# Attention rows and the first output-weight rows loaded in the recurrent core, twelve output-projection products between its last scan steps

**Profile.** The page is one execution under the profiler, slowest core; times in us unless marked ns, Lnnn a source line. Parts: engine busy times, 40 slices in busy tenths (PEclk is TensorE's granted clock), DMA queues, the critical chain, the costliest instruction groups (busy, mean ns, idle before and its releaser), DMA issues. The chain is left out here.

```text
span 2729.8 us, 34745 instructions
## 1 busy us (share of the span) xinstructions
PE 2492.3 (91%) x13968; PEld 1388.3 (51%) x13968; DVE 721.3 (26%) x1328; ACT 446.8 (16%) x881; POOL 136.4 (5%) x180
## 2 busy tenths in 40 slices
PE   7999999999998978887999877999998999899996
PEld 4656765555555757776445545333343443333332
DVE  1044902121212745554301213021111121111112
ACT  2021013323323322221002220000000000000001
POOL 0000003001110022210000000000000000000000
PEclk9999999999998999997999977999999999999998
DMA  5612353777782211011442123999998999999995
GB/s 171 180 62 86 107 162 101 258 258 262 251 281 101 77 32 21 6 27 43 165 179 99 62 90 145 403 409 405 405 404 362 389 405 391 368 381 405 404 420 236
DMA packets 198790, 615.17 MB, mean 225 GB/s; under 512 B 37566, under 2 KB 113149, under 8 KB 147501
## 3 DMA queue, kind: packets, MB, share of 16 engines
q1 hardware_dynamic: 186045, 572.78, 54.8%
q0 software_dynamic: 10272, 35.96, 4.0%
q10 hardware_dynamic: 2320, 4.23, 0.4%
HBM read 600.66 MB, written 15.01 MB: 226 GB/s over the span
## 5 line engine op out<-in xcount | busy, mean ns | idle before, releaser
L360 PE MATMUL bank<-ht,w 128*128 128x320 f32 (+1 forms) x1888 | 565.1, 441 | 3.7 <-PEq L237 2.6
L2582 PE MATMUL bank<-wexp,fr 128*64 128x512 f32 x2048 | 449.6, 597 | 11.9 <-issue 10.4
L360 PEld LDWEIGHTS bank<-ht,w 128*128 128x128 f32 (+1 forms) x1888 | 341.5, 192 | 140.2 <-issue 29.1
L2582 PEld LDWEIGHTS bank<-wexp,fr 128*64 128x64 f32 x2048 | 146.8, 138 | 299.6 <-issue 298.4
L2635 PE MATMUL bank<-wexp,ut 128*64 128x512 f32 x1024 | 223.5, 594 | 11.5 <-ACT ut L2545 11.0
L2500 DVE TENSOR_TENSOR x<-x,bank 128x512 f32<-128x512 f32 x160 | 110.0, 688 | 390.9 <-PE bank L2594 382.9
L2635 PEld LDWEIGHTS bank<-wexp,ut 128*64 128x64 f32 x1024 | 72.0, 137 | 152.7 <-issue 136.5
L2562 PE MATMUL bank<-oh,hn 128*128 128x256 f32 x512 | 129.4, 396 | 8.1 <-DVE oh L2486 6.8
L1183 PE MATMUL bank<-work,fr 128*128 128x512 f32 x256 | 116.2, 613 | 7.0 <-DMA work<-in_w_out 6.0
L2594 PE MATMUL bank<-ys,sg 128*128 128x512 f32 x256 | 115.8, 606 | 2.0 <-ACT sg L2535 2.0
L2562 PEld LDWEIGHTS bank<-oh,hn 128*128 128x128 f32 x512 | 93.1, 192 | 46.3 <-issue 27.3
(11 more groups left out here) (425 smaller groups left out, 2474.3 us busy)
## 6 DMA issues: line engine op xcount, KB each, us to landing
wexp<-in_w_e SPq DMA_DIRECT2D x384, 1024.0 KB, 11.9
w<-in_w_in SPq DMA_DIRECT2D x29, 2048.0 KB, 8.8
work<-in_cache_k SPq DMA_DIRECT2D x64, 512.0 KB, 5.5
x<-in_cache_v POOLq DMA_DIRECT2D x64, 512.0 KB, 5.5
work<-in_w_out SPq DMA_DIRECT2D x4, 2048.0 KB, 19.6
work<-in_w_out SPq DMA_DIRECT2D x2, 4096.0 KB, 13.3
work<-in_w_cq SPq DMA_DIRECT2D x1, 4096.0 KB, 13.6
ckk<-in_cache_mem_k SPq DMA_DIRECT2D x8, 512.0 KB, 7.7
```

The source lines that it names most:

```text
L360: ins = e.matmul(self.bank[self.bank_no[n]][:width, 0:TOK], self.w[:, c % 2, k, j:j + width], self.ht[:, k, :], start=(k == 0), stop=(k == ...
L2582: ins = e.matmul(half(bank[u // 4], a_), xg[buf][:, kk, P * h + SLOTS * a_:P * h + SLOTS * a_ + SLOTS], w[:, u % RING, a_, DE * k:DE * k + ...
```

**Starting point.**

| what | value |
|---|---|
| median of 3 runs | 2739.01 us (2732.66 to 2741.14) |
| the profiled execution's own time | 2731.44 us, span 2729.8 us |
| TensorE busy | 2492.3 us, 91% of the span |
| granted TensorE clock, mean of the span | 0.956 |
| 1257 to 1288 us, last scan steps and the barrier | TensorE busy 16.45 of 31.00 us, clock 0.59, DMA share 0.03 |
| 1288 to 1330 us, most of `rwkv_finish` | TensorE busy 35.69 of 42.00 us, clock 0.86, DMA share 0.86 |
| 1330 to 1345 us, its last early products | TensorE busy 15.00 of 15.00 us, clock 0.89, DMA share 0.00 |
| 1345 to 1460 us, `mix_out` products | TensorE busy 111.64 of 115.00 us, clock 1.00, DMA share 0.41 |

**Task.**

```python
def step(S, inp):                      # the recurrent scan, token by token
    r_t, k_t, v_t, kk_t, a_t, w_t = inp
    sa = jnp.einsum('bhij,bhj->bhi', S, -kk_t)
    S = S * w_t[:, :, None, :] + sa[..., None] * (kk_t * a_t)[:, :, None, :] + v_t[..., None] * k_t[:, :, None, :]
    return S, jnp.einsum('bhij,bhj->bhi', S, r_t)
...
mu = jnp.mean(y, -1, keepdims=True)    # per head
var = jnp.mean(jnp.square(y - mu), -1, keepdims=True)
y = ((y - mu) * lax.rsqrt(var + GN_EPS)).reshape(B, T, RW_WIDTH) * ln_g + ln_b
out = (y + bonus.reshape(B, T, RW_WIDTH)) * g
...
x = x + jnp.concatenate([rw_out, at_out], axis=-1) @ w_out      # rows 0 to 1023: recurrent, 1024 to 2047: attention
```

**Change tried.** The load of the attention rows moves from the finish to the end of the core, once the core has read `kk` from that place for the last time. The load of the attention half of weight chunk 0 moves there too, once the last batched products are done; since only the upper half of `work` is free then, the two chunks swap places in `work` (`1 - c` for `c`), and so do the tiles that later stages lay over them. Twelve of the forty early products are issued in the core, four each behind the serial steps at places 9, 11 and 13 (the fifth, sixth and seventh of the last eight). The counts of early products between the finish's own sums go from 14, 8 and 18 to 8, 6 and 14.

```diff
@@ -803,6 +803,11 @@
                         sp.wait_ge(si_turned, n - 1)
                     sp.dma_start(si[:, n % 2, :, :], I["state_wkv"][0, b, 8 * hg:8 * hg + 8].rearrange("h i j -> i h j")).then_inc(si_in[n % 2], 16)
                     n += 1
+            nq = len(list(quads()))
+            sp.wait_ge(ab_made, 6 * nq)
+            sp.dma_start(fr[:, 8:16, :], ao_d).then_inc(R["s_ao"], 16)
+            sp.wait_ge(qy_made, nq)
+            load_high_rows(sp, I, R, 0)
@@ -1169,12 +1174,34 @@
                 ins.then_inc(qy_made, 1)
                 for place in places(ti, q, 7):
                     chain(gi, place)
+            e.wait_ge(map_read, 2 * NGR)
             for place in range(16):
                 chain(NGR, place)
+                if place in (9, 11, 13):
+                    early_products(e, bank, fr, R, 2 * (place - 9), 4)
 
 
 MIX_EARLY = 5
+MIX_IN_CORE = 12
 MIX_BANK = [0, 1, 2, 3, 7, 1, 2, 3, 0, 1, 2, 3]
+
+
+def load_high_rows(sp, I, R, c):
+    src = I["w_out"][0].rearrange("(kt p) n -> p kt n", p=P)[:, KT // 2:, CH * c:CH * c + CH]
+    sp.dma_start(view(R["wf"], 0, 2, KT, CH)[:, 1 - c, KT // 2:, :], src).then_inc(R["s_whigh"][c], 16)
+
+
+def early_products(e, bank, fr, R, at, count):
+    w = view(R["wf"], 0, 2, KT, CH)
+    for i in range(at, at + count):
+        n, k = divmod(i, KT // 2)
+        k += KT // 2
+        c, t = divmod(n, 3)
+        if i == 0:
+            e.wait_ge(R["s_ao"], 16)
+        if k == KT // 2:
+            e.wait_ge(R["s_whigh"][c], 16)
+        mix_product(e, bank[MIX_BANK[n]], fr, w[:, 1 - c, k, :], k, t, k == KT // 2, False)
...
         @block.sync
         def _(sp):
             sp.dma_start(heads[:, :], C["c_heads"]).then_inc(s_c, 16)
-            sp.dma_start(fr[:, 8:16, :], ao_d).then_inc(s_ao, 16)
-            for c in range(2):
-                src = I["w_out"][0].rearrange("(kt p) n -> p kt n", p=P)[:, :, CH * c:CH * c + CH]
-                sp.dma_start(w[:, c, KT // 2:, :], src[:, KT // 2:, :]).then_inc(R["s_whigh"][c], 16)
+            load_high_rows(sp, I, R, 1)
             for t, (t0, m) in enumerate(TILES):
                 src = I["x_prompt"][0] if t < 2 else I["x_sample"].rearrange("b t d -> (b t) d")
                 sp.dma_start(R["x1"][:m, t, :], src[t0 % SP_:t0 % SP_ + m, :]).then_inc(R["s_x1"], 16)
             for c in range(2):
                 src = I["w_out"][0].rearrange("(kt p) n -> p kt n", p=P)[:, :, CH * c:CH * c + CH]
-                sp.dma_start(w[:, c, 0:KT // 2, :], src[:, 0:KT // 2, :]).then_inc(R["s_wlow"][c], 16)
-            sp.wait_ge(s_ao, 16)
+                sp.dma_start(w[:, 1 - c, 0:KT // 2, :], src[:, 0:KT // 2, :]).then_inc(R["s_wlow"][c], 16)
 
         @block.tensor
         def _(e):
-            at = [0]
+            at = [MIX_IN_CORE]
 
             def attention_half(count):
-                for _ in range(count):
-                    n, k = divmod(at[0], KT // 2)
-                    k += KT // 2
-                    c, t = divmod(n, 3)
-                    if at[0] == 0:
-                        e.wait_ge(s_ao, 16)
-                    if k == KT // 2:
-                        e.wait_ge(R["s_whigh"][c], 16)
-                    mix_product(e, bank[MIX_BANK[n]], fr, w[:, c, k, :], k, t, k == KT // 2, False)
-                    at[0] += 1
+                early_products(e, bank, fr, R, at[0], count)
+                at[0] += count
...
-            attention_half(14)
+            attention_half(8)
...
-            attention_half(8)
+            attention_half(6)
...
             for c in (2, 3):
                 sp.wait_ge(t_made, 3 * c - 3)
-                sp.dma_start(w[:, c % 2, :, :], kt(I["w_out"][0])[:, :, CH * c:CH * c + CH]).then_inc(s_w[c % 2], 16)
+                sp.dma_start(w[:, 1 - c % 2, :, :], kt(I["w_out"][0])[:, :, CH * c:CH * c + CH]).then_inc(s_w[c % 2], 16)
             sp.wait_ge(t_made, 9)
-            sp.dma_start(w[:, 0, :, :], kt(I["w_cq"][0])).then_inc(s_w[0], 16)
+            sp.dma_start(w[:, 1, :, :], kt(I["w_cq"][0])).then_inc(s_w[0], 16)
             for b in range(4):
                 sp.dma_start(ckk[:, b, :, :], ckd[b]).then_inc(S["s_ck"][b], 16)
             sp.wait_ge(t_made, 12)
-            sp.dma_start(view(S["wf"], 8192, XH, D), I["w_co"][0].rearrange("(h p) n -> p h n", p=P)).then_inc(S["s_wco"], 16)
+            sp.dma_start(view(S["wf"], 0, XH, D), I["w_co"][0].rearrange("(h p) n -> p h n", p=P)).then_inc(S["s_wco"], 16)
...
-    cvv, wco = view(S["wf"], 0, 4, 2, XW), view(S["wf"], 8192, XH, D)
+    cvv, wco = view(S["wf"], 8192, 4, 2, XW), view(S["wf"], 0, XH, D)
```

More of the change, by code:

```diff
@@ L167, in build @@
                  "s_wlow": [sems.lasting(f"wmix{i}_low_in") for i in range(2)], "s_whigh": [sems.lasting(f"wmix{i}_high_in") for i in range(2)],
-                 "s_x1": sems.lasting("x1_in"), "s_wco": sems.lasting("wco_in"), "s_ck": [sems.lasting(f"ckk_in{i}") for i in range(4)]}
+                 "s_x1": sems.lasting("x1_in"), "s_ao": sems.lasting("attention_in"), "s_wco": sems.lasting("wco_in"), "s_ck": [sems.lasting(f"ckk_in{i}") for i in range(4)]}
             with ExitStack() as tmp:
@@ L192, in build @@
                 sems.clear()
-                rwkv_core(ph, I, O, R)
+                rwkv_core(ph, I, O, ao_d, R)
                 sems.clear()
-                rwkv_finish(ph, I, O, C, ao_d, R)
+                rwkv_finish(ph, I, O, C, R)
                 sems.clear()
@@ L703, in _, with rwkv_core @@
             memory(KT * 8 - at[0])
-def rwkv_core(ph, I, O, R):
+def rwkv_core(ph, I, O, ao_d, R):
     nc, pool_dma_sem, sem, bank, cm, cw, pcol, prm, fr = ph
@@ L1186, in mix_product, with rwkv_finish @@
     return ins
-def rwkv_finish(ph, I, O, C, ao_d, R):
+def rwkv_finish(ph, I, O, C, R):
     nc, pool_dma_sem, sem, bank, cm, cw, pcol, prm, fr = ph
@@ L1193, in rwkv_finish @@
     s_made, s_read, sq, fch, fdone = sem("gn_sums"), sem("gn_read"), sem("gn_squares"), sem("gn_chain"), sem("gn_sqrt")
-    s_c, s_ao, nb_made, nb_read = sem("gn_consts_in"), sem("attention_in"), sem("gn_spread"), sem("gn_spread_read")
+    s_c, nb_made, nb_read = sem("gn_consts_in"), sem("gn_spread"), sem("gn_spread_read")
     epsb = R["al"]("gneps", [P, 1])
@@ L2035, in _ @@
                     for k in ks:
-                        ins = mix_product(e, bank[MIX_BANK[n]], fr, w[:, c % 2, k, :], k, t, n >= MIX_EARLY and k == 0, k == ks[-1])
+                        ins = mix_product(e, bank[MIX_BANK[n]], fr, w[:, 1 - c % 2, k, :], k, t, n >= MIX_EARLY and k == 0, k == ks[-1])
                     ins.then_inc(t_made, 1)
@@ L2052, in _ @@
                 for k in range(KT):
-                    ins = e.matmul(bank[j][:, 0:TOK], w[:, 0, k, P * j:P * j + P], ht[:, k, :], start=(k == 0), stop=(k == KT - 1))
+                    ins = e.matmul(bank[j][:, 0:TOK], w[:, 1, k, P * j:P * j + P], ht[:, k, :], start=(k == 0), stop=(k == KT - 1))
                 ins.then_inc(t_made, 1)
```

**Predicted.** Only TensorE's in-order stream and its waits were taken to set the end. Gains of 6.0, 3.0, 2.3 and about 1.8 us less losses of 3.0 and 1.6 gave net -8.5 us: 2730.5 us, 8 in 10 between 2723 and 2738.

**Effect.** The edit hardly moved the run time (-0.31%).

The changed kernel takes 2730.61 us (median of 6 runs, 2727.18 to 2733.77) against 2740.07 us of the kernel before beside it (2732.66 to 2743.19). The ratio is 0.9969, with a 95% interval from 0.9954 to 0.9984: faster, by 9.5 us.

A forecast was written before the change was run, and what follows sets the result against it.

The forecast's parts named there:

- The wait for the weights goes: Finish, after the head sums: TensorE's wait until the first output-weight rows land disappears, 6.0 us gained.
- the half-clock start of the products behind it: Finish: the fourteen early products start at half clock, 14.98 us instead of 12.0; this loss goes, 3.0 us gained.
- The other terms of the sum: Gained: filled VectorE gaps 2.3 us, recovered scan clock about 1.8; lost: first burst's half-clock start 3.0, finish waiting on VectorE 1.6.
- The weights loaded in the core come in time: Core: weights requested before the eight last steps, needed at about 1271.2; even a 14.3 us load is late by under 1 us.
- Products fill three gaps of the scan: Last scan steps: products fill three of TensorE's waits for VectorE, about 0.77 us each, 2.3 us gained.
- the scan steps behind them run at a recovered clock: Last scan steps: small products take 1.12 us instead of 0.68 at fallen clock; recovery gains about 1.8 us.
- The first burst between the steps loses 3.0 us at half clock: Scan: the first burst of moved products starts at half clock, losing what the finish's first products lost, 3.0 us.
- The shorter finish waits on VectorE: Finish: with less to do, TensorE waits for VectorE's squares, then root and reciprocal, about 1.6 us together added.
- After the barrier: Start of the finish: after the barrier TensorE sums the heads, then stands 5.97 us until the first output-weight rows land.
- the two big terms: Finish: the wait for the weights, 6.0 us, and the early products' half-clock loss, 3.0 us, both gone.
- the small ones: Scan and finish: gaps 2.3 and recovered clock 1.8 us gained; first burst's half clock 3.0 and VectorE waits 1.6 lost.
- a gain of more than 0.3%: Whole kernel: faster by more than 0.3% (8.2 us), chance 0.50; within 0.3% 0.46; slower 0.04.

**Why the prediction was right, and which parts were not.**

The main cause of the measured gain is that the output-weight rows are there when the finish wants them. Before, TensorE stood 5.97 us until they landed, and then issued its first 28 passes at half clock for a time, 14.98 us in all. With the two loads moved and every product left in the finish, the wait is gone and the passes take 12.18 us: the 5.97 and 2.80 us are 8.77 us of the 9.04 us by which that kernel's stretch, from the first of the eight last scan steps to the next stage's first load, is shorter (87.40 to 78.36 us). The whole change has 78.64 us there. Measured side by side, the loads alone stood at 0.9959 of before (0.9945 to 0.9974) and the change at 0.9971 (0.9960 to 0.9983).

Point by point:

- *The wait for the weights goes, 6.0 us, and the half-clock start of the products behind it, 3.0 us.* Right, as above. The other terms of the sum, all for the products between the scan steps, were 2.3 and 1.8 us won and 3.0 and 1.6 us lost, 0.5 us lost together: the sum itself gave all of the gain to the loads, and the loads alone bear it out. The wait and the clock loss hang together: with the attention rows alone loaded early, the wait shrank from 5.97 to 2.73 us, and the 28 passes behind it took 12.25 us: in that trace the clock was not lost. The Trainium skill, "TensorE: Matmul & The Clock Gate", section "HAM oscillation — how this bites in real kernels", describes a tile that starts slowly because TensorE idled for a DMA ahead of it; these two runs agree, with 14.98 us behind the long wait and 12.25 us behind the short one.
- *The weights loaded in the core come in time, even if they take 14.3 us.* Right: the load took 8.0 us and landed 5.8 us before the first product.
- *Products fill three gaps of the scan in which TensorE waited for VectorE, 2.3 us, and the scan steps behind them run at a recovered clock, 1.8 us.* The gaps were filled: the three steps behind a burst of products start at once. The clock's part was sized too small: a step took 1.04 us instead of 1.90, three times, and the turn of the state 0.60 us instead of 1.03, 3.0 us together.
- *The first burst between the steps loses 3.0 us at half clock.* Sized a little too large: it took 5.85 us to the next step, the other two 3.63 each, so 2.2 us.
- *The shorter finish waits on VectorE, 1.6 us.* Right: 0.98 and 0.41 us.
- *What the sum left out.* The spread of the reciprocals over the features took 6.31 us instead of the 4.57 us of the kernel before, 1.7 us more: the clock fell to 0.50 within it, though TensorE stood idle for only 0.41 us ahead of it. With the change traced a second time it took 6.23 us. The last products behind it lost about the same in both kernels: 28 passes took 13.88 us where 0.43 us each, as at full clock, would be 12.0, and before 32 passes took 15.61 us where it would be 13.8. The head sums won 0.65 us (6.20 instead of 6.85 us).
- *"After the barrier": a step that failed, though it cost the forecast nothing.* The prediction took TensorE's 7.37 us of idle time behind the scan as given (7.38 us with the change), and said that only TensorE's stream and its waits set the end. But with the twelve products in one burst behind the last step, this idle time fell to 2.06 us, and the stretch to 74.96 us, 3.7 us below the change. There the last store of the state is issued by GpSimd while the burst runs; in the six other traces, the kernel before and the change among them, the head sums begin 6.44 to 6.46 us after this store's issue. By the kernel's text the end of the block waits until the store has landed; the wait itself stands in no row of the profile, so that part is argued. Products between the steps push the store back; those behind them run while it is under way.

The total came out as forecast (2730.61 against 2730.5 us, stretch 8.76 against 8.5 us shorter), since the two big terms were right; that the errors of the small ones largely cancelled was luck. The gain of 0.31% (0.16 to 0.46) does not decide between a gain of more than 0.3% and one within it, to which the prediction gave 0.50 and 0.46. The twelve products show no gain of their own: against the loads alone, the scan grew by 8.17 us (29.06 less 20.89) and the finish shrank by 7.89 us (50.09 less 42.20). Traced again side by side, the scan grew by 7.89 us and the finish shrank by 9.20 us, 1.31 us in favour of the products, while the whole kernel was 3.1 us slower with them (2730.22 and 2727.08 us, with intervals that overlap).

What stays open: the whole-kernel ratio of the loads alone was 0.9987 on one chip and 0.9959 on the other, and only the second is what the stretch asks for. On the first chip, the kernel with the attention rows alone loaded early was no slower than with both loads (2728.82 and 2729.46 us), though its stretch is 3.0 us longer. Outside the stretch, the profiled executions differ by up to 12.5 us (2730.6 less 78.64 is 2652.0 us; 2717.8 less 78.36 is 2639.4 us), and the stretch of the kernel before is known from one execution. I put the difference down to scatter, but no run settles it.

**What to carry to other kernels.**

Where an engine waits for a transfer at the head of a stage, price the wait together with what its clock loses behind it, and try first to issue the transfer earlier; here this alone gave as much as the whole change (0.9959 and 0.9971 of before, side by side). Work put into the gaps of a serial chain delays all that hangs on the chain's end, here the last store of the state. It may be better placed where the engine is idle behind the chain, while the store is under way: here that made the stretch 3.7 us shorter in one trace, and in the whole kernel's time it is not shown against the change. When a change of a few us is drowned by the scatter of single executions, compare one stretch between two fixed instructions.

**What the runs showed of the hardware.**

The clock follows what TensorE did before, not only whether it stood idle. In the last scan steps of the kernel before, TensorE was busy 14.98 of 21.13 us and never idle for over 1.4 us, and the mean granted clock was 0.56: small products with short gaps did not hold it. In the changed kernel one burst of eight large passes raised it from 0.50 to 1.00. It was lost again in the finish with hardly any idle time: from 1328.00 to 1331.60 us, within the spread of the reciprocals (products with 16 rows of weights), TensorE was busy all the time and the clock was 0.50; no run separates what about these products matters.

Idle time counts too. The changed kernel and the one with one burst behind the last step both leave the scan at 1.00. With 2.06 us of idle time the clock stayed there, and the head sums took 4.55 us; with 7.38 us it was 0.50 at the end of the idle time, and they took 6.20 us. First the kernel with one burst, then the changed kernel:

```profile
1297.00:1299.00 2.00, 0.00 (x0) 0.00 (x0) 0.00 (x0) 0.00 (x0) 0.00 (x0) 1.00 0.00 0
```

```profile
1298.80:1300.50 1.70, 0.00 (x0) 0.00 (x0) 0.00 (x0) 0.00 (x0) 0.00 (x0) 1.00 0.45 77
...
1302.00:1304.10 2.10, 0.00 (x0) 0.00 (x0) 0.00 (x0) 0.00 (x0) 0.00 (x0) 0.50 0.00 0
```

The Trainium skill, "TensorE: Matmul & The Clock Gate", section "What's actually happening", says that throttling is the default and activity releases it; the burst between the steps agrees, 0.50 ahead of it and 1.00 behind it.
